# Moving 24 convolution taps per layer from the attention steps to the mLSTM steps, and one subtraction ahead of a softmax normalisation

### What is the reference?

```python
def causal_dwconv(u, buf, w, b):                       # w: (31, 512)
    xp = jnp.concatenate([buf.astype(u.dtype), u], axis=1)
    y = lax.conv_general_dilated(xp, w[:, None, :], (1,), 'VALID', ..., feature_group_count=512)
    return y + b, xp[:, -30:]

def sink_attention(q, k, v, mask, sinks):
    ...
    s = jnp.where(mask, jnp.einsum('bnqgrd,bnkgd->bngrqk', qg, k) * (d ** -0.5), -jnp.inf)
    mx = jnp.maximum(s.max(axis=-1), sk)
    p = jnp.exp(s - mx[..., None])
    den = p.sum(axis=-1) + jnp.exp(sk - mx)
    return jnp.einsum('bngrqk,bnkgd->bnqgrd', p / den[..., None], v)

def mlstm_chunk(carry, xs):
    ...
    dmat = jnp.exp(log_d - m_t[..., None])
    s = jnp.einsum('bhtd,bhsd->bhts', q, k) * dmat
    num = jnp.einsum('bhts,bhsv->bhtv', s, v) + w_prev[..., None] * jnp.einsum('bhtk,bhkv->bhtv', q, c)
    ...
    c_new = decay[..., None, None] * c + jnp.einsum('bhs,bhsk,bhsv->bhkv', wts, k, v)

def layer(x, pos, st, w, prompt):
    ...
    uc, conv_new = causal_dwconv(glu_a * jax.nn.sigmoid(glu_b), conv_buf, w['w_dconv'], w['b_dconv'])
    y_b = jax.nn.silu(layernorm(uc, ...)) @ w['w_conv_out']
    x = x + (g_a * y_a + g_b * y_b + g_c * y_c) @ w['w_out']
    ...
```

### What does the change do?

Per layer, the 16 attention steps 21 to 36 get 24 taps instead of 48 (two in each even step instead of four, one in each odd step instead of two). Steps 37, 38 and 42 get five instead of four, and steps 43 to 50 seven instead of four; as 124 taps are all there are, the last three of step 50 are cut off and it keeps four. Within a step of VectorE, `block_att_lo` (steps 29, 33 and 37) now stands in front of `softmax_unit_2`, the normalisation of a unit's probabilities. The computation is the same.

```diff
-BUSY = {10: 2, 14: 0, 15: 0, 16: 3, 17: 1, 18: 1, 19: 0, 20: 1, 39: 0, 40: 3, 41: 1, **{n: 2 for n in range(21, 37, 2)}}
+BUSY = {10: 2, 14: 0, 15: 0, 16: 3, 17: 1, 18: 1, 19: 0, 20: 1, 39: 0, 40: 3, 41: 1, 37: 5, 38: 5, 42: 5,
+        **{n: 1 if n % 2 else 2 for n in range(21, 37)}, **{n: 7 for n in range(43, 51)}}
 TAPS_AT = [BUSY.get(n, 4) if CONV_FROM <= n < CONV_TO else 0 for n in range(N_PIECES)]
...
                     if n == 20:
                         output_sample()
+                    if n - 1 in VALUES_AT[1::2]:
+                        block_att_lo(VALUES_AT.index(n - 1) // 2)
                     if n - 2 in SCORES_AT:
                         softmax_unit_2(SCORES_AT.index(n - 2))
                     if n == 22:
                         sample_att_lo()
-                    if n - 1 in VALUES_AT[1::2]:
-                        block_att_lo(VALUES_AT.index(n - 1) // 2)
                     if n in SCORES_AT:
                         softmax_unit_1(SCORES_AT.index(n))
```

### What did one profiled run look like?

One profiled execution on the slowest core, in us unless ns is written; L12 is line 12 of the kernel. 1 busy time (PEld: TensorE's weight loads), 2 busy tenths in 40 slices (PEclk: granted clock), 3 DMA queues, 4 the chain that ended last, 5 costly groups with the idle time before them and its releaser, 6 DMA issues.

```text
span 1098.9 us, 19480 instructions
## 1 busy us (share of the span) xinstructions
PE 1052.1 (96%) x7950; PEld 999.5 (91%) x7950; DVE 796.6 (72%) x1433; ACT 538.1 (49%) x961; POOL 70.6 (6%) x67
## 2 busy tenths in 40 slices
PE   5999999999999999999979999999998989999997
PEld 3999889888898999999979998998898989999996
DVE  4577896864798778775565879877658877877563
ACT  3546565333535556553344456642444445655432
POOL 0010000222100000000000200012330000000000
PEclk9999999987999999999989999998999999999998
DMA  9654546353455675556476555463554557666561
GB/s 258 145 139 122 133 111 164 94 153 95 145 154 153 166 227 170 171 163 180 144 181 156 156 114 142 119 176 90 135 162 133 169 136 233 179 180 179 163 184 47
DMA packets 318498, 168.13 MB, mean 153 GB/s; under 512 B 25174, under 2 KB 317334, under 8 KB 318218
## 3 DMA queue, kind: packets, MB, share of 16 engines
q1 hardware_dynamic: 318266, 165.83, 54.7%
q10 hardware_dynamic: 144, 1.07, 0.2%
HBM read 160.38 MB, written 9.71 MB: 155 GB/s over the span
## 4 chain that ended last, share of the span: by engine, by line
PE 78%; DVE 10%; ACT 5%; DMA 3%; issue 3%; SPq 0%; DVEq 0%
PE ps_tile L860 15%; PE ps_tile L861 15%; PE ps_tile L862 15%; PE work L860 7%; PE work L862 7%; PE work L861 7%; DVE w_lo L1691 2%; DVE uc L1792 2%; ACT w_hi L1243 2%; DMA w_raw<-in_w_in 2%; PE work L1052 1%; ACT scores L1373 1%; PE work L1085 1%; PE work L1087 1%; PE work L1065 1%
## 5 line engine op out<-in xcount | busy, mean ns | idle before, releaser
L1691 DVE TENSOR_TENSOR w_lo<-w_raw,w_hi 128x1024 fp32r<-128x1024 f32 (+1 forms) x288 | 343.6, 1200 | 125.5 <-ACT w_hi L1243 125.3
L1243 ACT ACTIVATE w_hi<-w_raw 128x1024 fp32r<-128x1024 f32 (+1 forms) x288 | 295.0, 1027 | 202.9 <-DMA w_raw<-in_w_in 98.0
L860 PE MATMUL ps_tile<-h_hi,w_hi 128*128 128x280 f32 (+2 forms) x944 | 287.4, 304 | 10.2 <-DVE h_lo L1701 10.2
L861 PE MATMUL ps_tile<-h_lo,w_hi 128*128 128x280 f32 (+2 forms) x944 | 280.2, 297 | 0.0
L862 PE MATMUL ps_tile<-h_hi,w_lo 128*128 128x280 f32 (+2 forms) x944 | 279.6, 296 | 0.0
L860 PEld LDWEIGHTS ps_tile<-h_hi,w_hi 128*128 128x128 f32 (+1 forms) x944 | 182.7, 194 | 16.2 <-issue 13.8
L861 PEld LDWEIGHTS ps_tile<-h_lo,w_hi 128*128 128x128 f32 (+1 forms) x944 | 182.5, 193 | 1.2
L862 PEld LDWEIGHTS ps_tile<-h_hi,w_lo 128*128 128x128 f32 (+1 forms) x944 | 182.2, 193 | 0.6
L1792 DVE SCALAR_TENSOR_TENSOR uc<-u_pad,vec,uc 128x272 f32<-128x272 f32 x240 | 125.9, 578 | 0.1
L860 PE MATMUL ps_tile<-xg_hi,w_hi 128*128 128x280 f32 (+1 forms) x368 | 107.1, 291 | 6.4 <-DVE x L1749 6.4
L862 PE MATMUL ps_tile<-xg_hi,w_lo 128*128 128x280 f32 (+1 forms) x368 | 106.7, 290 | 0.0
(11 more groups left out here) (337 smaller groups left out, 1879.9 us busy)
## 6 DMA issues: line engine op xcount, KB each, us to landing
w_raw<-in_w_in SPq DMA_DIRECT2D x98, 512.0 KB, 4.0
w_raw<-in_w_ffn_gate SPq DMA_DIRECT2D x44, 512.0 KB, 3.9
w_raw<-in_w_ffn_up SPq DMA_DIRECT2D x44, 512.0 KB, 3.9
w_raw<-in_w_ffn_down SPq DMA_DIRECT2D x32, 512.0 KB, 3.6
w_raw<-in_w_out SPq DMA_DIRECT2D x16, 512.0 KB, 3.6
w_raw<-in_w_ffn_down SPq DMA_DIRECT2D x14, 384.0 KB, 3.5
w_raw<-in_w_in SPq DMA_DIRECT2D x20, 256.0 KB, 3.7
c_head<-in_state_mlstm_c SPq DMA_DIRECT2D x8, 512.0 KB, 3.8
```

What stands on the lines that cost most here:

```text
L860: mm(out, hi[:, k, :], a_hi[:, k0 + k, f:T], start=first, stop=False, skip_group_check=True)
L861: mm(out, hi[:, k, :], a_lo[:, k0 + k, f:T], start=False, stop=False, skip_group_check=True)
L1243: go(h, r, ACT.Copy).then_inc(w_hi_ready, 1)
L1691: tt(lo, r, h.bitcast(F32), ALU.subtract).then_inc(w_split[n % SLOTS], 1)
```

### How fast was the old version?

| | |
|---|---|
| time, median of 3 (lowest to highest) | 1100.52 us (1096.15 to 1105.27) |
| profiled execution: time, span | 1100.75 us, 1098.9 us |
| TensorE busy | 1052.1 us, 96% of the span |
| VectorE busy | 796.6 us, 72% |
| ScalarE, GpSimd busy | 538.1 us (49%), 70.6 us (6%) |
| the taps (line 1792, 240 instructions) | 125.9 us, mean 578 ns |
| VectorE busy in 128 to 144 us and 144 to 160 us (attention, layer 0) | 15.13 and 15.49 of 16 us |
| VectorE busy in 216 to 224 us and 232 to 240 us (mLSTM, layer 0) | 3.27 and 3.21 of 8 us |
| granted TensorE clock in 144 to 160 us and 232 to 240 us | 1.00 and 0.57 |

### Did it help?

Slower: a run takes 0.73% more time than it did.

The changed kernel takes 1106.80 us (median of 20 runs, 1100.55 to 1115.24) against 1097.51 us for the kernel before (median of 20 runs, 1091.79 to 1105.27): ratio 1.0073, 95% interval 1.0054 to 1.0092. It is slower by 0.7%, some 8 us; the two medians alone would give 1.0085. Ratios and means leave out a run that lies over 1.5% above the fastest run of its kernel, which happened once, in the kernel with nothing but four taps moved.

The account below looks back on a forecast made before the run. The prediction took TensorE, busy for 96% of the span, to set the pace. Its terms were 1100.5 - 3.5 (attention stall) + 3.5 (later first addition) + 1 (slow taps and clock) = 1101 us, between 1094 and 1109 us.

Parts of the forecast that it names:

- No change that counts: Whole kernel: 1101 us forecast, with a chance of 0.79 for within 1% of the time before.
- the attention stall: Attention steps: a block's first values product waits for the lower half of the block before; nearly all goes, -3.5 us.
- the freed VectorE time in the attention steps: Attention steps: 24 taps fewer free 10.4 us of VectorE per layer; most buys nothing, as TensorE hardly waits there.
- the moved taps of the later mLSTM steps: Steps after 43: added taps fall into slack, since VectorE idles 4.73 us two steps on for ScalarE's next weights.
- The slow case of the forecast: mLSTM steps: slack doesn't take the moved taps; 48 taps cost 20.6 us, 1121 us; slower by over 1% had chance 0.13.
- the four taps lengthen the wait for the first addition: Steps 42 and 43: four more taps delay the first addition to the state by 1.7 us, 3.5 us over both layers.
- slow taps beside GpSimd: Taps beside GpSimd's work are slow, 5.20 us for four; 1 us added for that and clock lost in a longer stall.

Follow-up runs that it names:

- The attention half: Against the kernel before: subtraction ahead of the normalisation and 24 taps fewer per layer in steps 21 to 36, steps 37 to 50 as before; 1099.03 us, ratio 1.0000.

### Why was the prediction right about the small change, and what it mis-sized?

The main cause of the measured outcome (ratio 1.0073, 1106.80 against 1097.51 us): four taps per layer, one in step 42 and three in step 43, stand in VectorE's queue in front of the first addition to the mLSTM state, for which TensorE's next outer product waits, and TensorE spends more time at half clock there: over 85 us from step 42 on, 34 us in both layers before and 48 us after. With these four taps alone moved there, out of steps 37 and 38, and nothing else changed, the kernel took 1112.69 us, ratio 1.0122. With the whole change but these four taps, which went into steps 37 and 38 instead, it took 1098.27 us, ratio 1.0003.

The forecast was 1101 us, between 1094 and 1109 us, and the time lies in that range. There is luck in this. The forecast started from 1100.5 us, the median of three runs, and 20 runs of the kernel before gave 1097.51 us; the same terms on that base give 1098.5 us (as written they add up to 1101.5), and a range moved down by the same 3 us would have missed 1106.80 us. "No change that counts" stood for 1 us, and some 8 us came. Step by step:

- That the attention stall of 3.8 us over both layers would go, for 3.5 us: right. The profile shows 0.4 us left, and the reorder alone (the subtraction ahead of the normalisation, no tap moved) made the kernel 0.35% faster (0.9965, 0.9933 to 0.9997), some 3.8 us. The thinner taps weren't needed for it: the reorder alone, with every tap where it was, left 0.4 us too.
- That the freed VectorE time in the attention steps buys nothing else: right as far as it can be told. The attention half with its 24 taps left out of the kernel came to ratio 1.0000 (0.9974 to 1.0026).
- That the moved taps of the later mLSTM steps fall into slack: right. With steps 44 to 50 as in the change and only the four taps kept out of steps 42 and 43, the kernel was not slower than before (1.0003, 0.9975 to 1.0031). The slow case of the forecast, 1121 us because the outer products of every head wait, didn't come.
- That the four taps lengthen the wait for the first addition by 3.5 us: the right place, and counted from the first tap of step 42 the addition did come 1.66 us later in layer 0, where 1.7 us was forecast. In the waits it made 1.8 us in the changed kernel (1.2 to 3.0 us) and 3.1 us with the four alone (1.2 to 4.3 us). The changed kernel falls short in layer 0 (0.41 to 0.53 us), where TensorE had lost time at half clock (0.84 over 10.80 us) in front of the wait.
- That 1 us is enough for slow taps beside GpSimd "and for clock lost in a longer stall": this term failed. The slow taps were no part of it: the fifth tap of step 42 cost 0.41 us (5.20 to 5.61 us). But the mean clock over the runs went from 0.974 to 0.965, and time x (1 - clock), a rough measure of what the half clock took, from about 28.6 us (27.7 and 29.4 in two sets of runs of the kernel before) to 38.4 us. So the clock took some 10 us where the forecast had at most one.

The forecast could have seen the risk: already before the change, TensorE's clock averaged 0.86 and 0.75 over the stretches of 12.0 and 13.7 us right behind this wait. A stall there is followed by the small products of a head, and what came with it was more than its own length. Between steps 45 and 46 the two layers together spent 10.3 us at half clock before, 17.2 us with the change, and 24.0 us with the added taps in the mLSTM steps and the attention steps as before. The longest single wait was 2.4 us.

The wait isn't the whole story, though. Behind each of the five waits of 2.0 to 2.4 us in the profiles the stretch had a clock of 0.61 to 0.69. Behind waits of 0.2 to 0.8 us it had anything from 0.75 to 1.00, and twice it fell to 0.84 with no wait in front at all. The Trainium skill tells on "TensorE: Matmul & The Clock Gate" (A second HAM failure mode: psum-queue depth-cycling) of another kernel, in bf16 and cycling through PSUM banks, in which TensorE idles briefly and often between groups of products and its clock swings between half and full. The traces here agree that the clock swings behind waits of at most 2.4 us; no run here shows that frequent short idling is the reason.

Shown are where the taps act, that they alone suffice, and that the time goes with the clock. What makes the clock fall, in the stretch behind the wait and elsewhere, is not shown. It also stays open why the change without the four taps came to 1.0003 and didn't keep the 0.35% of the reorder; short stretches at half clock behind step 39 (granted clock 0.92 and 0.93, 1.6 us longer in each layer) appear in all kernels with the new order, in one layer or in both, but in the reorder alone the gain was kept.

### What carries over to other kernels?

Before moving work into an engine's "free" steps, look at which instruction behind it in the queue another engine waits for: of these 24 taps 20 left the time where it was and four did not, and those four found room in steps 37 and 38. Don't price a new stall of TensorE by its length alone; look at the granted clock of the stretch behind it. Where the clock already dipped, 3 us more of waiting came with 13 us more of time here. And where times of a kernel scatter by 1%, compare time x mean clock over many runs: here it stayed within 4 us over kernels 18 us apart, which told lost clock from lost work.

### What did the runs show of the hardware that was not expected?

Taps beside GpSimd's work are not each slow. Four taps of step 42 took 5.20 us before and five took 5.61 us after; four of step 44 took 3.37 us and seven took 4.60 us. Each further tap cost 0.41 us, as elsewhere (two take 0.91 us, four 1.73 us). In step 42 of the kernel before, the last two of the four taps took 0.49 us each, and the first two over 2 us (ns: shortest, median, longest):

```profile
L1792 DVE SCALAR_TENSOR_TENSOR uc<-u_pad,vec,uc x2: 2133/2224/2316, 201.4 to 203.6; 128x272 f32<-128x272 f32 x2
```

GpSimd had two instructions there, of 1.89 and 2.17 us: what is paid is about the length of each, once, however many taps follow. The Trainium skill says on "SBUF — State Buffer" (Who interferes with whom) that a VectorE instruction with two inputs in SBUF contends with a GpSimd instruction that reads SBUF, and that contention on the port pair they share is an exclusive lock. These numbers agree.
